# Neighbourhood attention in a two-block kernel: the order of scores, turnings and values alternates from unit to unit, with longer lags and one more buffer of two kinds

### What does this kernel compute?

```python
def neighbourhood_attention_2d(q, k, v, rpb):
    ...
    scale = HEAD_DIM ** -0.5
    s = jnp.einsum('brqhd,brakhd->bhrqak', q5, kr).astype(jnp.float32) * scale + bias[None]
    s = jnp.where(col_mask[:, None, :], s, -jnp.inf)
    p = jax.nn.softmax(s, axis=(-2, -1))
    o = jnp.einsum('bhrqak,brakhd->brqhd', p.astype(v.dtype), vr)
    return o.reshape(B, S, H, Dh)

def second_block(...):
    ...
        oa = mixture_of_dilations(heads(qa, N_HEADS_DIL), heads(ka, N_HEADS_DIL), heads(va, N_HEADS_DIL), rel_bias)
        ob = neighbourhood_attention_2d(heads(qb, N_HEADS_NA), heads(kb, N_HEADS_NA), heads(vb, N_HEADS_NA), na_rpb[i])
        ya = oa.reshape(B, S, WIDTH_DIL) @ w_branch_dil[i]
        yb = ob.reshape(B, S, WIDTH_NA) @ w_branch_na[i]
        merged = jax.nn.sigmoid(ga) * ya + jax.nn.sigmoid(gb) * yb
    ...
```

### What does the change do?

The lags grow: turnings run 3 units behind the scores instead of 2, values 5 instead of 3. `NP` (the exponentials) gets a fourth buffer and `NPT` (the turned tiles) a third, and the waits on freed buffers move by one unit. The order within a step alternates: TensorE does scores, turnings, values in even steps and values, turnings, scores in odd ones; VectorE and ScalarE take the reads of the scores (or the exponentials) before the copy of the turned tile in even steps and after it in odd steps. The reciprocal stays last in each step of VectorE. ScalarE's `then` moves behind both parts of the step and is still called with the unit of the turned tile.

```diff
@@ -191,9 +191,8 @@
-        NP = [cols(35 * PAGE + 768 * k, 35 * PAGE + 768 * (k + 1)) for k in range(3)]
-        _pt = 40 * PAGE
-        NPT = [[cols(_pt + 768 * k + 384 * i, _pt + 768 * k + 384 * (i + 1)) for i in range(2)] for k in range(2)]
+        NP = [cols(35 * PAGE + 768 * k, 35 * PAGE + 768 * (k + 1)) for k in range(4)]
+        NPT = [[cols(_pt + 384 * i, _pt + 384 * (i + 1)) for i in range(2)] for _pt in (40 * PAGE, 40 * PAGE + 768, 34 * PAGE)]
@@ -637,14 +636,16 @@
-        NA_UNITS, TURN_LAG, OUT_LAG = 32, 2, 3
+        NA_UNITS, TURN_LAG, OUT_LAG = 32, 3, 5
...
         def na_pe(pe):
-            for u in range(NA_UNITS + OUT_LAG):
+
+            def scores(u):
+
...
+            for u in range(NA_UNITS + OUT_LAG):
+                for step in (scores, turned, out) if u % 2 == 0 else (out, turned, scores):
+                    step(u)
+
         def na_dve(dve, then):
...
                     dve.wait_ge(S("na_turned"), 2 * t + 2)
-                    if t >= 2:
-                        dve.wait_ge(S("na_out"), t - 1)
-                    dve.tensor_copy(NPT[t % 2][1][:, 0:128 * n], ps[:, 5, 0:128 * n]).then_inc(S("na_pt_dve"), 1)
+                    if t >= 3:
+                        dve.wait_ge(S("na_out"), t - 2)
+                    dve.tensor_copy(NPT[t % 3][1][:, 0:128 * n], ps[:, 5, 0:128 * n]).then_inc(S("na_pt_dve"), 1)
+
+            def inverse(u):
+
                 if u < NA_UNITS:
                     k = 2 * (u % 4)
                     dve.wait_ge(S("na_exp"), 2 * u + 2)
                     dve.reciprocal(na_inv[:, k:k + 2], na_sum[:, k:k + 2]).then_inc(S("na_inv"), 1)
+
+            for u in range(NA_UNITS + OUT_LAG):
+                for step in (scores, turned, inverse) if u % 2 == 0 else (turned, scores, inverse):
+                    step(u)
+                if u < NA_UNITS:
                     then(u)
 
         def na_act(act, then):
...
                         act.wait_ge(S("na_scores_read"), 2 * u + i + 1)
-                        if u >= 3:
-                            act.wait_ge(S("na_turned"), 2 * (u - 2))
+                        if u >= 4:
+                            act.wait_ge(S("na_turned"), 2 * (u - 3))
                         act.activation(y, x, ACT.Exp, bias=na_min[:, k:k + 1], scale=-1.0,
                                        accum_out=na_sum[:, k:k + 1]).then_inc(S("na_exp"), 1)
...
                     act.wait_ge(S("na_turned"), 2 * t + 1)
-                    if t >= 2:
-                        act.wait_ge(S("na_out"), t - 1)
-                    act.activation(NPT[t % 2][0][:, 0:128 * n], ps[:, 4, 0:128 * n], ACT.Copy)\
+                    if t >= 3:
+                        act.wait_ge(S("na_out"), t - 2)
+                    act.activation(NPT[t % 3][0][:, 0:128 * n], ps[:, 4, 0:128 * n], ACT.Copy)\
                         .then_inc(S("na_pt_act"), 1)
-                    then(t)
+
+            for u in range(NA_UNITS + OUT_LAG):
+                for step in (scores, turned) if u % 2 == 0 else (turned, scores):
+                    step(u)
+                if 0 <= u - TURN_LAG < NA_UNITS:
+                    then(u - TURN_LAG)
```

More of the change, by code:

```diff
@@ L660, in na_pe, with turned @@
                     mm.then_inc(S("na_scores"), 1)
+            def turned(u):
                 t = u - TURN_LAG
@@ L672, in na_pe, with out @@
                             at = 384 * i + j * P
-                            mm = pe.transpose(ps[:, 4 + i, j * P:(j + 1) * P], NP[t % 3][:, at:at + P], ident[:])
+                            mm = pe.transpose(ps[:, 4 + i, j * P:(j + 1) * P], NP[t % 4][:, at:at + P], ident[:])
                         mm.then_inc(S("na_turned"), 1)
+            def out(u):
                 o = u - OUT_LAG
@@ L688, in na_pe, with scores @@
                             mm = pe.matmul(ps[64 * i:64 * i + 64, 6 + o // 4 % 2, m % 4 * P:(m % 4 + 1) * P],
-                                           V2[:, c0 // 8 + j, at:at + HD], NPT[o % 2][i][:, j * P:(j + 1) * P],
+                                           V2[:, c0 // 8 + j, at:at + HD], NPT[o % 3][i][:, j * P:(j + 1) * P],
                                            start=j == 0, stop=j == n - 1)
                     mm.then_inc(S("na_out"), 1)
+            for u in range(NA_UNITS + OUT_LAG):
+                for step in (scores, turned, out) if u % 2 == 0 else (out, turned, scores):
+                    step(u)
         def na_dve(dve, then):
-            for u in range(NA_UNITS + OUT_LAG):
+            def scores(u):
                 if u < NA_UNITS:
@@ L729, in na_act, with turned @@
                         x = NSC[u % 2][:, 384 * i:384 * i + 128 * n].rearrange("p (r j c) -> p r j c", j=n, c=8)
-                        y = NP[u % 3][:, 384 * i:384 * i + 128 * n].rearrange("p (j r c) -> p r j c", j=n, c=8)
+                        y = NP[u % 4][:, 384 * i:384 * i + 128 * n].rearrange("p (j r c) -> p r j c", j=n, c=8)
                         act.wait_ge(S("na_scores_read"), 2 * u + i + 1)
-                        if u >= 3:
-                            act.wait_ge(S("na_turned"), 2 * (u - 2))
+                        if u >= 4:
+                            act.wait_ge(S("na_turned"), 2 * (u - 3))
                         act.activation(y, x, ACT.Exp, bias=na_min[:, k:k + 1], scale=-1.0,
                                        accum_out=na_sum[:, k:k + 1]).then_inc(S("na_exp"), 1)
+            def turned(u):
                 t = u - TURN_LAG
@@ L768, in na_pool @@
                     k = 2 * (u % 4) + i
-                    x = NP[u % 3][:, 384 * i:384 * i + 128 * n]
+                    x = NP[u % 4][:, 384 * i:384 * i + 128 * n]
                     ins = pool.tensor_scalar(x, x, na_inv[:, k:k + 1], 1.0, ALU.mult, ALU.mult)
```

### Where does the old version spend its time?

The page is one execution under the profiler, slowest core; times in us unless marked ns, Lnnn a source line. Parts: engine busy times, 40 slices in busy tenths (PEclk is TensorE's granted clock), DMA queues, the critical chain, the costliest instruction groups (busy, mean ns, idle before and its releaser), DMA issues.

```text
span 2113.1 us, 28515 instructions
## 1 busy us (share of the span) xinstructions
PE 2027.6 (96%) x10940; PEld 1606.0 (76%) x10940; DVE 1453.7 (69%) x1796; ACT 866.5 (41%) x1401; POOL 1108.2 (52%) x780
## 2 busy tenths in 40 slices
PE   7999999999998899999999899998999999999997
PEld 5878776988866678888855557786788888878885
DVE  7999887631967934444255566867877777788988
ACT  6222253330135143433256671145544444543443
POOL 2585823247963366666533473472887877750000
PEclk9999999999999899999999999999999999999998
DMA  7472580053323234333262202313122222256543
GB/s 291 149 162 90 127 226 26 11 199 102 101 92 122 98 130 150 124 137 131 80 197 62 64 6 110 141 65 133 40 90 90 90 67 84 70 192 245 175 145 110
DMA packets 85094, 249.68 MB, mean 118 GB/s; under 512 B 16807, under 2 KB 23767, under 8 KB 83775
## 3 DMA queue, kind: packets, MB, share of 16 engines
q1 hardware_dynamic: 70704, 189.70, 27.2%
q10 hardware_dynamic: 11184, 40.65, 5.2%
q0 software_dynamic: 3072, 17.51, 3.0%
HBM read 191.30 MB, written 54.56 MB: 116 GB/s over the span
## 4 chain that ended last, share of the span: by engine, by line
PE 72%; DVE 17%; ACT 5%; issue 3%; DMA 2%; POOL 1%; SPq 0%; ACTq 0%; DVEq 0%; POOLq 0%
PE ps L3742 31%; PE ps L3859 8%; PE ps L3360 7%; DVE back L2509 6%; PE ps L3777 3%; PE ps L3815 2%; PE ps L3678 2%; PE ps L360 2%; PE ps L536 1%; PE ps L383 1%; PE ps L521 1%; PE ps L3325 1%; PE ps L3513 1%; PE ps L515 1%; DVE h_high L2593 1%
## 5 line engine op out<-in xcount | busy, mean ns | idle before, releaser
L1926 POOL TENSOR_TENSOR up_parts<-front,up_parts 128x512 fp32r<-128x512 f32 x120 | 188.6, 1581 | 74.6 <-ACT up_parts L2246 73.9
L3859 PE MATMUL ps<-ffn_parts,w_parts 128*128 128x512 f32 x924 | 214.3, 394 | 5.6 <-DVE ffn_parts L3146 5.4
L3859 PEld LDWEIGHTS ps<-ffn_parts,w_parts 128*128 128x128 f32 x924 | 175.2, 190 | 44.1 <-DVE w_parts L3138 3.8
L3742 PE MATMUL ps<-t_high,up_parts 128*128 128x512 f32 x640 | 204.0, 390 | 1.2 <-ACT back L2253 0.8
L1926 POOL TENSOR_TENSOR gate_parts<-front,gate_parts 128x512 fp32r<-128x512 f32 x96 | 134.8, 1406 | 108.7 <-ACT gate_parts L2246 108.7
L3742 PE MATMUL ps<-tg_high,gate_parts 128*128 128x512 f32 x512 | 166.0, 392 | 2.7 <-ACT back L2253 2.7
L3742 PE MATMUL ps<-h_high,up_parts 128*128 128x512 f32 x480 | 154.7, 389 | 0.3 <-DVE back L2920 0.2
L2509 DVE TENSOR_TENSOR back<-back 128x256 f32<-128x256 f32 (+10 forms) x105 | 137.5, 1310 | 23.1 <-ACT back L2153 15.1
L3742 PEld LDWEIGHTS ps<-t_high,up_parts 128*128 128x128 f32 x640 | 120.1, 188 | 27.4 <-issue 1.4
L1862 POOL TENSOR_TENSOR w_parts<-front,sb_zero 128x1024 fp32r<-128x1024 f32 x25 | 55.6, 2223 | 155.1 <-PE ps L3678 66.1
L2253 ACT ACTIVATE back<-ps 128x512 f32<-128x512 f32 x128 | 75.7, 591 | 129.5 <-PE ps L3742 129.5
(11 more groups left out here) (461 smaller groups left out, 5235.1 us busy)
## 6 DMA issues: line engine op xcount, KB each, us to landing
front<-w_up SPq DMA_DIRECT2D x44, 512.0 KB, 4.3
front<-w_ada SPq DMA_DIRECT2D x32, 512.0 KB, 3.7
front<-w_down SPq DMA_DIRECT2D x22, 512.0 KB, 3.7
back<-w_down SPq DMA_DIRECT2D x22, 512.0 KB, 4.5
front<-w_in SPq DMA_DIRECT2D x16, 512.0 KB, 3.9
front<-w_out SPq DMA_DIRECT2D x16, 512.0 KB, 4.6
residual<-back ACTq DMA_DIRECT2D x2, 4096.0 KB, 16.7
back<-w_ada SPq DMA_DIRECT2D x16, 512.0 KB, 5.7
```

The costliest lines, as they stand in the source:

```text
L1926: pool.tensor_tensor(parts[:, BANK:], src, parts[:, 0:BANK].bitcast(F32), ALU.subtract)\
L3742: mm = pe.matmul(o, parts[:, at + k * P:at + (k + 1) * P], x, start=p in (1, 2, 5) and k == 0 and q == 0, stop=k == 3 and q == 2, skip_gro ...
L3859: mm = pe.matmul(ps[:, (4 if p in (2, 5, 3) else 0) + m, :], weights[:, w_ * BANK + m * P:w_ * BANK + (m + 1) * P], half_of(x, x_), start= ...
```

### How long did it take before?

| | |
|---|---|
| median of 3 runs | 2113.58 us (2111.47 to 2116.25) |
| profiled execution | 2114.95 us, span 2113.1 us |
| mean granted TensorE clock | 0.987 of full speed |
| TensorE (PE) busy | 2027.6 us, 96% of the span |
| VectorE (DVE) busy | 1453.7 us, 69% |
| ScalarE (ACT) busy | 866.5 us, 41% |
| GpSimd (POOL) busy | 1108.2 us, 52% |
| chain that ended last | PE 72%, DVE 17%, ACT 5%, issue 3% |

### What was predicted before the run?

The prediction took TensorE to bound the kernel, at 2.6 us per unit in the mean. Losses of 10 + 9 = 19 us, and 1 us more for lower clock, gave 2133 us, slower, range 2119 to 2146.

### What happened to the run time?

Run time went up by 1.3%.

The changed kernel takes 2139.13 us (2137.12 to 2140.65, 4 runs) against 2112.52 us (2111.06 to 2116.25, 4 runs) for the kernel before: a ratio of 1.0127, 95% interval 1.0115 to 1.0139. It is slower by 1.3%.

A forecast was written before the change was run, and what follows sets the result against it.

The forecast's parts named there:

- the ring: Neighbourhood attention: a round of two units through scores, VectorE, ScalarE's copy and next turning takes 6.2 us against 5.2; 10 us lost.
- 4 us off for the units with two key tiles: Scores of unit 3 to 31: estimated deduction from 14 rounds' 87 us, leaving 83 us against 73 before.
- The splits of the branch inputs: ScalarE's high part (1.05 us) and VectorE's low part (1.20 us) precede the next read: about 2.2 us four times, 9 us.
- The lower clock: Stretches at a lower granted clock, since TensorE will stand idle more often: 1 us more.
- The way to the other side: ScalarE and VectorE run ahead, added lag removes TensorE's waits: stage ends 5 us earlier, 2108 us; chance of faster 0.09.

### Why was the prediction right, and where it was short?

**The main cause.** The alternating order puts a ring of dependences through four instruction streams that run in order, and the ring takes longer than TensorE's work for the same two units. In even steps ScalarE takes the exponentials before it copies the turned (transposed) tile out of its only place in PSUM, so the next turning waits for them; VectorE comes to the even unit's scores only behind the reciprocal of the odd unit; and TensorE does the next odd scores only behind that turning. A clean round of two units, with no split of a branch input in it, takes 6.12 us in the trace of the changed kernel, against 5.2 us for two units in the mean before. TensorE's wait for the copies grew from 7.9 to 28.2 us. The kernel took 2139.1 us in place of 2112.5. With one order in every step again, lags and buffers kept, the kernel took 2120.4 us in place of 2139.1; with only ScalarE's even steps turned round (copy first), 2120.3 us, and the wait for its copy fell to 2.4 us. The order of two steps on an engine that is 41% busy was worth 19 us. The other cause is the longer lag, which delays the high part of a branch input (below).

ScalarE's and VectorE's instructions keep their program order in the timelines shown, and the ring rests on that. The Trainium skill says the same in "PSUM — Partial Sum Buffer", Engine vs sequencer instructions, where the queues of these engines are called strict FIFO; the trace agrees, where the copy of a turned tile starts right behind exponentials that it does not need, a pair of which takes 1.2 us.

**The ring, forecast at 10 us.** The prediction took a ring of 6.2 us for two units, against 5.2, and 4 us off for the units with two key tiles. In the trace after, a clean round is 6.12 us, and one that reads the scores of the shorter units 5.34 us. The 13 rounds from the turning that starts at 1195.98 us to the one at 1287.94 us, if all were at the full clock, are 10 x 6.12 + 3 x 5.34 = 77.2 us without the splits; 26 units at 2.60 us, the pace before, are 67.6 us. The difference is 9.6 us: this term was right. The 2.60 us hold what the splits of the kernel before cost there, so the terms are entries of an account and not effects of single edits.

**The splits of the branch inputs, forecast at 9 us.** Four times ScalarE makes the high part of an output of the earlier attention and VectorE the low part. The prediction held that four rounds become about 2.2 us longer each, by the wait of VectorE for ScalarE's high part and by the low part itself, both ahead of the next read of scores. The two full rounds with a split are 8.28 and 8.27 us, 2.2 us above 6.12, and the two with the shorter units 7.37 and 7.38 us, 2.0 above 5.34: 8.4 us for the four. With the low parts moved one unit later the kernel took 2126.9 us, 12.3 us less. That the high part comes late is the work of the longer lag and not of the order: `then` on ScalarE is called with the unit of the turned tile, so that a lag of 3 in place of 2 moved the high part into the very step in which VectorE wants it. With one order restored and the high part one step earlier, as in the kernel before, it took 2110.2 us (ratio to the kernel before 0.9994, interval 0.9984 to 1.0004). With one order and the high part left late it took 2120.4 us. In the alternating order the same move by itself gave only 4.8 us (2134.4 us), as the low part stays on the ring.

**The lower clock, forecast at 1 us: the step that was mis-sized.** The prediction allowed 1 us for stretches of lower granted clock. The rounds without a split that took longer than 6.12 us took 7.63, 7.03, 7.62, 6.72, 7.63, 6.33 and 6.24 us; together they are 6.4 us over. The last of them ran at the full clock:

```profile
1281.70:1287.94 6.24, 4.61 (x45) 3.26 (x45) 3.41 (x12) 3.82 (x11) 3.68 (x7) 1.00 0.01 4
```

It is 0.12 us over because the tile that ScalarE copies in it has three key tiles and not two, as in other rounds, so a few tenths of the 6.4 us are such copies and some 6 us the clock. In the first, third and fifth the turning took 1.51 us in place of 0.85 and the scores behind it 1.61 in place of 0.87, at 1.2 GHz instead of 2.4: 1.4 us in each. The granted clock of the stage was 0.88 after and 0.96 before. The turning and the scores, 1.7 us at the full clock, lie on the ring themselves. The prediction had both in its ring, but at the full clock, and gave 1 us for all stretches below it; what it mis-sized is that this work, behind the waits, takes nearly twice as long at 1.2 GHz. With 0.87 us of useless transposes in each gap the round stayed at 6.06 us, the clock of the stage rose to 0.92, and the median was 3.3 us lower; that points the same way, though the two intervals overlap.

The Trainium skill has such a fall of the clock as well: "TensorE: Matmul & The Clock Gate", HAM oscillation, tells of kernels whose matmul engine falls back to its lower clock again and again because it waits between bursts, and pays for it in each burst. The trace agrees, with a turning of 1.51 us behind a wait of 4.33, though here it pays in six of 13 rounds and not in each.

The account: 9.6 + 8.4 + 6.4 = 24.4 us in these 13 rounds, and the trace has 92.0 - 67.6 = 24.4. The stage as a whole is 24.3 us longer and began 1.6 us later in this execution, which lies ahead of the changed code. The forecast was 19 + 1 = 20 us, the difference of the medians 26.6; about 2 us of that are in no round of the account, and where they come from stays open.

**The way to the other side that did not come.** The strongest rival was that ScalarE and VectorE run far enough ahead for the longer lag to take TensorE's waits away, 2108 us. They do not: in VectorE's program the read of the next scores stands behind the reciprocal of the unit before, and no lag of the turning changes that. With the ring and the late high part both undone, the kernel that keeps only the longer lags and the extra buffers took 2110.2 us, which is no measurable gain; 6.5 us of waits for the copies remained, against 7.9.

### What carries over to other kernels?

In a pipeline of engines that run in order, follow one ring round: from an instruction through every semaphore and every place in a queue back to itself, and add up durations. If that sum is more than the busiest engine's work for the same units, more lag and more buffers of what is not on the ring don't help; here the order of two steps on an engine that is mostly idle did. A second place in PSUM for the turned tiles, the one buffer that lies on this ring, was not tried. Side work that is called with a lagged index moves when the lag is changed, so look at who waits for it in the same step.

### What did the runs show of the hardware?

- A lower granted clock costs even where TensorE has slack in the mean, as soon as TensorE's work is itself part of the ring: 7.63 us for a round instead of 6.12.
- The granted clock fell behind waits of 3.07 to 4.33 us five times in the changed kernel. It also fell where no wait was that long: the stretch from 1278.40 to 1280.00 us was at 0.57, and the longest wait after the one of 4.33 us, which ended at 1256.28, was 1.73 us. In the kernel before a turning took 1.51 us at 0.50 behind a wait of 1.69 us (at 1189.84).
- The alternating order does save TensorE a little time, which the ring then hides. In the chain of waits, two units' scores back to back took 1.49 us and two units' values 1.46 us in the changed kernel; singly a unit's scores took 0.87 us and its values 0.81 us in the kernel before. The pieces of the changed kernel, then of the kernel before:

```profile
1282.55 1.49 PE ps L660 x8
...
1290.22 1.46 PE ps L695 x24
```

```profile
1219.62 0.81 PE ps L688 x12
1220.43 0.87 PE ps L659 x4
```

- VectorE's low part took 1.20 us at 1215.24 us of the kernel before, where it started ahead of GpSimd's tensor_scalar, and 1.53 us at 1252.42 us of the changed one, where such a pair of GpSimd's was under way. GpSimd's pair took 2.04 us in the first case and 1.14 in the second. A GpSimd tensor_tensor that started under the low part took 1.69 us in place of 0.72. In these rows the one that started second is the one that took longer; the order in which the two start was not varied by itself, and GpSimd's spans are rough. The kernel before, then the changed one:

```profile
1215.24 1.20 DVE L2959 TENSOR_TENSOR branch_low<-back,branch_high 128x1024 fp32r<-128x1024 f32 x1
1215.41 2.04 POOL L770 TENSOR_SCALAR back<-back,sb_na_inv 128x384 f32<-128x384 f32 x2 [1.75 <-DVE sb_na_inv L720]
```

```profile
1249.01 0.72 POOL L1950 TENSOR_TENSOR branch_first<-front,branch_first 128x256 fp32r<-128x256 f32 x1
...
1251.74 1.14 POOL L804 TENSOR_SCALAR back<-back,sb_na_inv 128x384 f32<-128x384 f32 x2 [2.01 <-DVE sb_na_inv L739]
...
1252.85 1.69 POOL L1950 TENSOR_TENSOR branch_first<-front,branch_first 128x256 fp32r<-128x256 f32 x1
```
